# State products first, value products second, in the output of a gated linear attention

### Which function is being tuned?

```python
A = jnp.where(causal, jnp.einsum("bnihd,bnjhd->bnhij", q_dec, k_dec), 0.0)
o_intra = jnp.einsum("bnhij,bnjhv->bnihv", A, vc)
kv_upd = jnp.einsum("bnjhd,bnjhv->bnhdv", k_to_end, vc)

def step(state, inp):
    q_d, decay, upd = inp
    o = jnp.einsum("bihd,bhdv->bihv", q_d, state)
    return decay[..., None] * state + upd, o
...
o = o_intra + jnp.moveaxis(o_inter, 0, 1)
...
gla = rmsnorm(o, gla_norm_gain).reshape(B, S, GLA_WIDTH) * jax.nn.silu(z_g)
y = jnp.concatenate([attn, gla], axis=-1) @ w_out
return x + y
```

### What does the change do?

Within `gla_output`, the four products with the state are now issued first, for heads 0 to 3, which alternate between the row halves; then the four with the values. Before, each head had its state product and directly behind it its value product. A bank's accumulation now starts with the first head that writes it (j = 0) and stops with the last value product (j = 1). Operands, sizes, number of products and waits are the same.

```diff
                     for h in range(GH):
                         j, o = divmod(h, 2)
                         rows = slice(GK * o, GK * o + GK)
-                        dst = o_half[o][:, j * GV:(j + 1) * GV]
-                        nc.tensor.matmul(dst, q_dec[rows, t, j, :], state[rows, j, :], start=True, stop=False)
-                        last = nc.tensor.matmul(dst, a_t[:, o, j, :], vb[:, t, h * GV:(h + 1) * GV],
-                                                start=False, stop=True)
+                        nc.tensor.matmul(o_half[o][:, j * GV:(j + 1) * GV], q_dec[rows, t, j, :], state[rows, j, :],
+                                         start=(j == 0), stop=False)
+                    for h in range(GH):
+                        j, o = divmod(h, 2)
+                        last = nc.tensor.matmul(o_half[o][:, j * GV:(j + 1) * GV], a_t[:, o, j, :],
+                                                vb[:, t, h * GV:(h + 1) * GV], start=False, stop=(j == 1))
                     last.then_inc(o_filled, 1)
```

### What does the profiler show before the change?

One profiled execution on the slowest core, in us unless ns is written; L12 is line 12 of the kernel. 1 busy time (PEld: TensorE's weight loads), 2 busy tenths in 40 slices (PEclk: granted clock), 3 DMA queues, 4 the chain that ended last, 5 costly groups with the idle time before them and its releaser, 6 DMA issues.

```text
span 243.2 us, 4921 instructions; the slowest of 8 cores (239.8 to 243.2 us)
## 1 busy us (share of the span) xinstructions
PE 223.9 (92%) x1424; PEld 199.1 (82%) x1424; DVE 173.8 (71%) x308; ACT 148.3 (61%) x297; POOL 65.3 (27%) x107
## 2 busy tenths in 40 slices
PE   4699987798999999999899999999999999999990
PEld 4599987797998989898688988889968777787880
DVE  4564489669998988987977584289997656764523
ACT  2567776389584868746445365459759874791421
POOL 3012448137082552627000000400021234060101
PEclk9859999799999999999999999999999999999997
DMA  5999992573747534250130669335321503573022
GB/s 105 290 314 336 338 317 87 166 250 127 217 179 256 179 96 146 108 165 13 40 135 0 172 185 222 135 143 155 116 99 76 174 3 97 163 197 152 0 86 86
DMA packets 13161, 37.24 MB, mean 153 GB/s; under 512 B 1352, under 2 KB 4304, under 8 KB 13136
## 3 DMA queue, kind: packets, MB, share of 16 engines
q1 hardware_dynamic: 13136, 36.94, 47.8%
HBM read 35.87 MB, written 1.06 MB: 152 GB/s over the span
## 4 chain that ended last, share of the span: by engine, by line
PE 67%; issue 8%; DVE 7%; DMA 7%; ACT 4%; POOL 3%; SPq 1%; POOLq 0%; ACTq 0%; DVEq 0%
PE acc L1540 28%; PE m_bank L1518 15%; PE acc L1462 4%; DMA x_raw<-x 4%; DMA w_raw<-w_kr 3%; PE m_bank L1584 2%; PE m_bank L1567 2%; DVE kx L1100 2%; PE m_bank L1654 2%; POOL rstd L568 2%; PE sfx L1673 2%; ACT junk L696 1%; PE m_bank L1634 1%; PE m_bank L1633 1%; PE g_bank L1549 1%
## 5 line engine op out<-in xcount | busy, mean ns | idle before, releaser
L1540 PE MATMUL acc<-w_slot,xt_own 128*128 128x512 f32 x240 | 58.9, 396 | 0.0
L1540 PEld LDWEIGHTS acc<-w_slot,xt_own 128*128 128x128 f32 x240 | 43.9, 188 | 10.0 <-issue 0.8
L1518 PE MATMUL m_bank<-kw_s,x_s 128*128 128x256 f32 x336 | 45.2, 291 | 5.2 <-DVE kw_s L1110 5.2
L1518 PEld LDWEIGHTS m_bank<-kw_s,x_s 128*128 128x128 f32 x336 | 42.6, 197 | 6.5 <-issue 6.5
L429 DVE SCALAR_TENSOR_TENSOR w_slot<-w_raw,const,w_slot 128x512 fp32r<-128x512 f32 x48 | 35.2, 778 | 9.8 <-ACT w_slot L419 9.7
L419 ACT ACTIVATE w_slot<-w_raw,const 128x512 fp32r<-128x512 f32 x46 | 30.1, 718 | 10.4 <-DMA w_raw<-w_groups 10.0
L1462 PE MATMUL acc<-wkr,xt_s 128*128 128x272 f32 x240 | 32.8, 290 | 0.8 <-DVE xt_s L1019 0.8
L1462 PEld LDWEIGHTS acc<-wkr,xt_s 128*128 128x128 f32 x240 | 31.0, 188 | 1.5 <-issue 1.2
L565 POOL TENSOR_SCALAR ms<-ss 128x1 f32<-128x1 f32 x16 | 5.2, 326 | 60.3 <-ACT junk L696 60.2
L1039 DVE TENSOR_TENSOR x_s<-x_raw,x_s 128x1024 fp32r<-128x1024 f32 x14 | 19.6, 1400 | 0.5
L696 ACT ACTIVATE junk<-x_raw 128x1024 bf16<-128x1024 f32 x16 | 16.8, 1050 | 3.0 <-DMA x_raw<-x 3.0
(11 more groups left out here) (203 smaller groups left out, 389.9 us busy)
## 6 DMA issues: line engine op xcount, KB each, us to landing
w_raw<-w_groups SPq DMA_DIRECT2D x28, 512.0 KB, 4.3
x_raw<-x SPq DMA_DIRECT2D x16, 512.0 KB, 4.5
xt_raw<-xt SPq DMA_DIRECT2D x14, 512.0 KB, 7.1
xt_raw<-xt_first SPq DMA_DIRECT2D x4, 256.0 KB, 5.8
bias<-bias_lines SPq DMA_DIRECT2D x1, 1024.0 KB, 11.1
y<-x SPq DMA_DIRECT2D x1, 1024.0 KB, 8.0
out<-probs_t SPq DMA_DIRECT2D x2, 320.0 KB, 2.3
w_raw<-w_kr SPq DMA_DIRECT2D x2, 272.0 KB, 5.5
```

What stands on the lines that cost most here:

```text
L1518: last = nc.tensor.matmul(m_bank[kt // 2][:, kt % 2 * GKW:kt % 2 * GKW + GKW], x_s[:, s, a, kt * P:(kt + 1) * P], kw_s[:, w, s, :], start= ...
L1540: last = nc.tensor.matmul(acc[b][:, :], src, w_home(g)[:, w, kt, :], start=(kt == 0 and n == 0), stop=(kt == KT - 1 and n == 2))
```

### How fast was the old version?

| what | before |
|---|---|
| median of 3 runs (lowest 243.91) | 244.05 us |
| the profiled execution, its own time | 245.0 us |
| its span, slowest core (core 0) | 243.2 us |
| spans of the other cores | 239.8 to 242.1 us |
| TensorE matmul busy | 223.9 us, 92% |
| VectorE busy | 173.8 us, 71% |
| ScalarE busy | 148.3 us, 61% |
| granted TensorE clock, core 0 | 0.972 |

### Faster or slower?

Faster: a run takes 1.2% less time than it did.

| what | before | after |
|---|---|---|
| median time (5 runs each) | 244.04 us | 240.95 us |
| ratio, 95% interval | | 0.988 (0.9865 to 0.9897) |
| span of the profiled execution, slowest core (core 0) | 243.2 us | 239.1 us |
| TensorE matmul busy, core 0 | 223.9 us | 218.7 us |
| granted TensorE clock, core 0 | 0.972 | 0.984 |

The kernel is 3.1 us faster, 1.2%; the interval of the ratio leaves 2.5 to 3.3 us. The prediction named 241.0 us. One of the five runs before took 263.0 us, in the slower state that some executions fall into, and is left out of the ratio.

The account below looks back on a forecast made before the run. TensorE was taken as the bound. Two calls saving 1.6 us each give 3.2 us, taken as 3.0 us for possible waits: 244.05 - 3.0 = 241.0 us, between 239.8 and 243.3 us.

Parts of the forecast that it names:

- What bounds the end: Core 0 from 185 us to 236.7 us: TensorE is the bound, so its savings shorten the span nearly one for one.
- The sum of a call: Each output call: 0.65 us state products, 0.2 us change of shape, 0.88 us value products; 1.73 us instead of 3.33 us.
- The slack behind the first call's output: First tile's gated output before its transposes: 2 us of room shrinks to about 0.5 us; 3.0 us saved, not 3.2 us.
- The other side: Output calls: 0.2 us belongs to each 128-column product, alternating halves stall, VectorE and ScalarE delay TensorE; 244.8 us, no separate chance.

### Why was the prediction right?

**Main cause.** The change was worth 3.1 us because TensorE, which on the slowest core has no idle piece in the chain of waits from the first call to the end of its work, goes between a 64-row and a 128-row product twice per call of the output instead of eight times, and because state products on the two row halves now run at the same time. A call takes 1.73 us instead of 3.33 us, and there are two calls, one per tile. The price of a change of shape is 0.194 us, shown by a kernel with the old order but state products over all 128 rows: its call took 1.78 us against 3.33 us and the kernel 243.03 us against 246.30 us on the same chip (its output mixes two heads). The overlap is 0.44 us per call, shown by the new order with all state products on one row half: 1.09 us for the four instead of 0.65 us, and 243.85 us for the kernel. A rival, that a value product waits for the state product which has just written its PSUM region, is out: with state and value products still alternating, but never on the same region twice running, a product kept its 0.42 us and the kernel its time (246.07 us against 246.30 us).

**One sum for all kernels.** With w = 0.2225 us for a product and c = 0.194 us for a change of shape, both from the full-row kernel and the one before (S is a product with the state, on 64 rows, V one with the values, on 128; a step is one product, or two that run at the same time on the two halves):

| order in a call | changes of shape | product steps | sum | measured |
|---|---|---|---|---|
| S V for each head (before) | 8 | 8 | 3.33 us (fitted) | 3.33 us |
| S V alternating, other regions | 8 | 8 | 3.33 us | 3.33 us |
| S S V V S S V V, halves paired | 4 | 6 | 2.11 us | 2.13 us |
| four S on one half, four V | 2 | 8 | 2.17 us | 2.18 us |
| four S, four V (the change) | 2 | 6 | 1.72 us | 1.73 us |
| the same, S as heads 0, 2, 1, 3 | 2 | 6 | 1.72 us | 1.74 us |
| S V for each head, all on 128 rows | 0 | 8 | 1.78 us (fitted) | 1.78 us |

Of the 1.60 us saved per call, six changes of shape are 1.16 us and two overlapped steps 0.44 us.

The Trainium skill, "TensorEngine Tiling (Array Packing)", section "Key Properties", states that changing the tiling mode, other than changing the tile within a mode, drains TensorE. The runs here agree in that going between 64 and 128 rows costs 0.194 us each time, and going from one row half to the other costs nothing that adds to a call (0.65 us for four state products in either order of the heads); that what passes in the 0.194 us is a drain, no run here shows.

**What bounds the end.** The prediction took TensorE's savings as savings of the kernel one for one, since the chain of waits held only TensorE there. It holds to within the waits told below: 3.2 us saved in the two calls, 3.1 us in the time.

**The sum of a call: right, with one change of shape counted under another name.** The prediction built it from neighbours in the same trace: four transposes of the same width at 0.44 us for the bare product, the four score products at 0.65 us for products kept on 64 rows, and the remaining 0.2 us of each product as the change of shape. 0.65 + 0.2 + 0.88 = 1.73 us was forecast, and 0.65 + 1.09 = 1.73 us (rounded pieces) was measured. But it said that one change of shape is left inside a call and read the 0.65 us of the score products as a partial overlap. There are two changes: the score products, too, follow products on 128 rows, so their 0.65 us holds one change (0.194 us) and two full steps (0.445 us), and the overlap is whole. The sum came out because the neighbour that was borrowed carried the same price.

**The slack behind the first call's output: this term was mis-sized.** The prediction thought that the gated output of the first tile would still be ready about 0.5 us ahead of its transposes, and set 0.2 us aside for waits. On core 0 nothing was left. The timeline of VectorE before (start us, us, engine, line, what; in brackets idle time before it and what ended it):

```profile
207.34 0.69 DVE L1272 SCALAR_TENSOR_TENSOR e_z<-z_s,e_z 128x512 f32<-128x512 f32 x1 [2.51 <-ACT e_z L873]
207.95 1.29 DVE L429 SCALAR_TENSOR_TENSOR w_slot<-w_raw,w_slot 128x512 fp32r<-128x512 f32 x2
```

The timelines of VectorE and of TensorE after the change:

```profile
204.79 0.69 DVE L1272 SCALAR_TENSOR_TENSOR e_z<-z_s,e_z 128x512 f32<-128x512 f32 x1 [1.91 <-ACT e_z L873]
205.73 1.29 DVE L429 SCALAR_TENSOR_TENSOR w_slot<-w_raw,w_slot 128x512 fp32r<-128x512 f32 x2 [0.24 <-ACT w_slot L419]
206.94 0.69 DVE L1301 TENSOR_TENSOR o_sb<-o_sb,e_z 128x512 f32<-128x512 f32 x1
```

```profile
207.34 0.60 PE L1567 MATMUL m_bank<-ident,gate_s 128*128 128x128 f32 x4
207.88 0.63 PE L1567 MATMUL m_bank<-ident,o_sb 128*128 128x128 f32 x4
```

And ScalarE's timeline after the change has what held VectorE up:

```profile
204.99 1.15 ACT L419 ACTIVATE w_slot<-w_raw 128x512 fp32r<-128x512 f32 x2 [0.31 <-DMA w_raw<-w_groups]
```

Measured from the start of the first call, TensorE reached these transposes 3.1 us earlier (20.1 us, then 17.1 us) and VectorE the multiply that feeds them only 1.25 us earlier (17.36 us, then 16.11 us), where 1.6 us had been counted. VectorE's product before it (L1272) did move by 1.58 us. The missing 0.33 us is in the step between them: a split of the weights (L429) stands ahead of the multiply on VectorE, it waits for ScalarE, and ScalarE waited 0.31 us for the transfer of those weights. So this step, taken to follow TensorE, followed a transfer. The multiply ends at 207.63 us and the transposes begin at 207.88 us; they came 0.13 us late. Before the change there were 2.1 us between the two.

The loss differs from core to core. From the first call to TensorE's last product, five of the eight cores saved 3.2 us and lost nothing. Core 0 saved 3.0 us. Core 2 saved 2.8 us: its eight transposes took 1.19 us instead of 0.87 us. Core 4 saved only 2.1 us: its transposes lost 0.26 us, and then a projection waited for the residual (PE and DVE of core 4 after the change: us in total, times, longest us):

```profile
PE acc L1540 <- DVE y L1313: 0.6, 1, 0.6
DVE y L1313 <- DMA y<-x: 2.6, 1, 2.6
```

That cost 0.8 us. The transfer of the residual landed 10.7 us after its issue there, and 5.4 us after it in the kernel before; why it was slower is not shown. Core 4 was not the slowest core in the trace (237.9 us), so its loss isn't in the 3.1 us. That the 0.2 us set aside came out near the 0.13 us of core 0 is luck: the waits went from 0 to over 1 us.

**The other side** was that the 0.2 us belongs to every product of 128 columns, that alternating row halves stall, and that VectorE and ScalarE make TensorE wait. The first two are not so: 0.22 us for such products when all use 128 rows, and pairs of records 7 ns apart on alternating halves. The third came in small, as told above.

### What carries over to other kernels?

When small products stand on a saturated TensorE, look at what a product costs against its neighbours of the same width: a product that takes twice its neighbours' time between others of another row count pays for the change of shape, here 0.194 us each way. Group products by the rows that they use, and keep products on different row halves in one group, so that they run at the same time; where a group can't be formed, running the narrow product over all rows would keep one shape. At 1.78 us a call it came close to the 1.73 us of the grouping; the rows that don't count would have to hold zeros, which was not tried here. After such a gain, look again at which operands now arrive last, and on every core: on the slowest one the gain used up 1.8 us of the 2.1 us of room between VectorE and TensorE, and on another a transfer that landed late took 0.8 us of the gain back.

### What did the runs show of the hardware that was not expected?

- Products on different row halves overlap also when they aren't neighbours in the program. In the order 0, 2, 1, 3 the records start in pairs 13 ns apart, and the four take 0.65 us; if starts followed the program, the first product of the upper half could not start before the second of the lower one has, and three steps and a change (0.2225 us a step, 0.194 us the change) would be 0.86 us. Two products on the same half do not overlap (1.09 us for four). The records don't name their head, so this is worked out from the starts and not read directly. Alternating the heads is thus worth nothing beyond 7 ns a call; that both halves are used in one group is what counts. The Trainium skill, "TensorE: Matmul & The Clock Gate", part "Packing small matmuls — row/col tiling", says that products on different row groups overlap, which the runs agree with; it also says that matmuls start strictly in program order, with which the starts measured here don't fit, and the measurement decides.
- The cost of a change of shape falls on both sides of it. In the starts of the records the usual step is 112 ns; the last record of a group is followed by the next shape after about 202 ns, and the first record of the new shape is followed by its second after 214 ns: 90 and 102 ns more, 192 ns together. Products of another kind pay it too: twelve projection products take 3.00 us right behind the score products and 2.81 us behind transposes on 128 rows (chain of waits of the kernel before, core 0):

```profile
182.86 2.81 PE acc L1540 x12
...
186.75 3.00 PE acc L1540 x12
```

- A product on 64 rows takes as long as one on 128 rows: 1.09 us for four of either, with one change of shape ahead of each four.
